# Wide and narrow matmuls of the up products, slice by slice in place of eight and eight

### What does this kernel compute?

```python
def conv_ffn(hn, w_up, conv_w, conv_b, w_down):
    u = dwconv(hn @ w_up, conv_w, conv_b)
    gate, val = jnp.split(u, 2, axis=-1)
    return (jax.nn.silu(gate) * val) @ w_down

def reference(...):
    ...
    h = h + g1 * mix_lat
    h = h + g2 * conv_ffn(rmsnorm(h, norm2_g[l]) * (1.0 + sc2) + sh2,
                          ffn_w_up[l], ffn_conv_w[l], ffn_conv_b[l], ffn_w_down[l])
    ...
    return rmsnorm(h, final_norm_g)
```

### What does the change do?

In `part`, one loop over the eight slices takes the place of two. Before, the eight wide matmuls of the product came first, then its eight narrow ones. Now each slice's wide matmul is followed by the same slice's narrow one. The `start` flag is written in another order and has the same value; `stop` and the signal stay on the last narrow matmul.

```diff
                 for k in range(HK):
-                    nc.tensor.matmul(halves, a[:, k, :], form(q, k)[1], start=(q in (0, 1, 3) and k == 0), stop=False,
+                    nc.tensor.matmul(halves, a[:, k, :], form(q, k)[1], start=(k == 0 and q in (0, 1, 3)), stop=False,
                                      skip_group_check=True)
-                for k in range(HK):
                     mm = nc.tensor.matmul(to[:, 0:HALF_T], b[:, k, :], form(q, k)[0], start=False, stop=(k == HK - 1),
                                           skip_group_check=True)
                 mm.then_inc(pq_ok, 1)
```

### Where does the old version spend its time?

How to read it: one execution, slowest core, us unless ns; L and a number is a source line. 1 busy time by engine, 2 the same in 40 slices (tenths; PEclk the granted TensorE clock), 3 DMA queues, 4 the chain that set the end, 5 groups by cost and what they waited for, 6 DMA issues and landing times.

```text
span 2588.0 us, 34753 instructions
## 1 busy us (share of the span) xinstructions
PE 2504.0 (97%) x12808; PEld 2056.3 (79%) x12808; DVE 1551.2 (60%) x1832; ACT 972.5 (38%) x1254; POOL 257.9 (10%) x327
## 2 busy tenths in 40 slices
PE   4999999999999898999999999999999999999997
PEld 2788888888756576888888888888888878888886
DVE  5545544474274236336788888888888853333345
ACT  3222222222334324224355555655555532222222
POOL 1000000000106223000001001001000010000000
PEclk8999999999999999999999999999999999999999
DMA  9855565786405455432566666666666562323223
GB/s 358 326 227 202 212 219 197 263 313 230 150 14 140 123 122 169 173 122 82 169 184 197 193 209 200 198 200 206 197 195 215 165 240 101 134 100 134 100 89 110
DMA packets 126357, 464.34 MB, mean 179 GB/s; under 512 B 19432, under 2 KB 39832, under 8 KB 95560
## 3 DMA queue, kind: packets, MB, share of 16 engines
q1 hardware_dynamic: 85088, 315.76, 34.5%
q0 software_dynamic: 27200, 130.23, 18.2%
q10 hardware_dynamic: 14000, 17.44, 1.9%
HBM read 425.14 MB, written 37.45 MB: 179 GB/s over the span
## 4 chain that ended last, share of the span: by engine, by line
PE 55%; DVE 2%; issue 1%; DMA 1%; ACT 1%; POOL 0%; SPq 0%; DVEq 0%; ACTq 0%; POOLq 0%
PE f_ps L2778 25%; PE f_late_ps L2834 8%; PE f_ps L2834 7%; PE f_late_ps L2837 4%; PE f_first_ps L2834 4%; PE f_ps L2837 3%; PE f_first_ps L2837 2%; DMA f_s<-in_w_up 1%; DVE h L2744 0%; PE f_late_ps L2802 0%; DVE f_lo L2421 0%; PE f_ps L2789 0%; DVE x_both L2600 0%; DVE f_u_lo L2459 0%; DVE h L2594 0%
## 5 line engine op out<-in xcount | busy, mean ns | idle before, releaser
L2206 ACT ACTIVATE f_hi<-f_raw 128x1024 fp32r<-128x1024 f32 x200 | 211.8, 1060 | 195.4 <-PE f_late_ps L2837 72.9
L2493 DVE TENSOR_TENSOR f_lo<-f_raw,f_hi 128x1024 fp32r<-128x1024 f32 x200 | 244.6, 1223 | 33.1 <-ACT f_hi L2206 33.0
L2778 PE MATMUL f_ps<-f_u_hi,f_hi 128*128 128x512 f32 x671 | 262.6, 391 | 1.5 <-DVE f_lo L2421 1.5
L2778 PE MATMUL f_ps<-f_u_hi,f_lo 128*128 128x512 f32 x671 | 262.6, 391 | 0.0
L2778 PE MATMUL f_ps<-f_u_lo,f_hi 128*128 128x512 f32 x671 | 262.5, 391 | 0.0
L2526 DVE SCALAR_TENSOR_TENSOR h<-f_ps,mod,h 128x512 f32<-128x512 f32 (+1 forms) x76 | 57.1, 751 | 318.0 <-PE f_ps L2778 318.0
L653 PE MATMUL i_ps<-hn,i_hi 128*128 128x512 f32 x608 | 237.5, 391 | 0.0
L2174 ACT ACTIVATE f_hi<-f_raw 128x1408 fp32r<-128x1408 f32 (+1 forms) x82 | 123.2, 1503 | 294.7 <-PE f_ps L2778 276.3
L2778 PE MATMUL f_ps<-x_both,f_hi 128*128 128x512 f32 x608 | 188.5, 391 | 1.8 <-PEq L1202 1.8
L647 PE MATMUL i_ps<-hn,i_hi 128*128 128x512 f32 x608 | 187.8, 390 | 0.0
L2421 DVE TENSOR_TENSOR f_lo<-f_raw,f_hi 128x1408 fp32r<-128x1408 f32 (+1 forms) x82 | 145.9, 1779 | 57.2 <-ACT f_hi L2174 56.8
(11 more groups left out here) (390 smaller groups left out, 5042.1 us busy)
## 6 DMA issues: line engine op xcount, KB each, us to landing
f_raw<-in_w_up SPq DMA_DIRECT2D x88, 1024.0 KB, 5.1
i_ring<-in_ada_rest POOLq DMA_DIRECT2D x64, 1024.0 KB, 5.3
f_raw<-in_w_down SPq DMA_DIRECT2D x64, 704.0 KB, 4.0
i_raw<-in_w_in SPq DMA_DIRECT2D x38, 1024.0 KB, 4.9
i_ring<-in_ada_first SPq DMA_DIRECT2D x32, 1024.0 KB, 7.3
f_s<-in_w_up SPq DMA_DIRECT2D x40, 512.0 KB, 7.6
f_raw<-in_w_up POOLq DMA_DIRECT2D x40, 512.0 KB, 5.5
f_s<-in_w_up POOLq DMA_DIRECT2D x40, 512.0 KB, 6.9
```

The lines of the kernel that those rows point to most:

```text
L2206: nc.scalar.activation(slot_of(w_hi, q), source(par, q), ACT.Copy).then_inc(bh_ok, 1)
L2493: nc.vector.tensor_tensor(slot_of(w_lo, q), source(par, q), slot_of(w_hi, q).bitcast(F32), ALU.subtract).then_inc(bl_ok, 1)
L2778: mm = nc.tensor.matmul(pt[s][:, :], m[:, k, :], v(k, slice(0, SEQ)), start=(k == 0 and n == 0), stop=(k == len(ks) - 1 and n == 2))
```

### What were the times without the change?

| what | us |
|---|---|
| median of 3 runs | 2588.55 (2587.79 to 2592.18) |
| the profiled execution | 2589.64 |
| its span, first to last instruction | 2588.0 |
| TensorE's matmuls busy | 2504.0 (97% of the span) |
| VectorE busy | 1551.2 (60%) |
| ScalarE busy | 972.5 (38%) |
| the seven products' stage | 1294.5 to 2084 us of the span |

### What did the forecast say?

The prediction took the stage of the seven products to be bound by TensorE's matmul rate; 2176 pairs at 4.2 ns more gave +9.1 us, so 2588.55 + 9.1 = 2597.7 us, range 2583.3 to 2612.3 us.

### What happened to the run time?

The edit hardly moved the run time (+0.27%).

| | before | after |
|---|---|---|
| median of 14 runs, us | 2588.21 | 2595.40 |
| lowest to highest, us | 2586.71 to 2593.15 | 2593.36 to 2599.43 |
| ratio of times, 95% interval | 1 | 1.0027 (1.0019 to 1.0035) |
| span of the profiled execution, us | 2588.0 | 2595.5 |

The changed kernel is 7.2 us slower. The forecast was 9.1 us, with the range from 5 us faster to 24 us slower. So the sign, the place and roughly the size were right.

A forecast was written before the change was run, and what follows sets the result against it.

The forecast's parts named there:

- The bound: Stage of the seven products: bound by the rate at which matmuls leave TensorE, 349.1 ns a pair before.
- Nothing else moves: Same matmuls, waits and signal; VectorE, ScalarE, SyncE and GpSimd keep their work, and nothing hides the cost.
- the long wait: TensorE's longest wait in the stage, to 1321.43 us, held by a low half from VectorE.
- The price of a pair: Wide and narrow in alternation: 353.3 ns against 349.1, over 2176 pairs +9.1 us.
- The first eight products: Those ahead of TensorE's longest wait: a few hundred ns more go into that wait, so they were left out.
- a clock that falls in this stage: Sign of being wrong; the granted clock was expected to stay at full in the stage of the seven products.
- The reason: A wide matmul's weight load has only the narrow one's 0.12 us to hide under; offered as what may be.
- The order costs nothing: Rival: a pair comes down to its parts, 346.7 ns; -5.2 us, 2583.3 us; chance 0.29.
- The rule of the Trainium skill: Matmuls leave warm at columns over 2.4 GHz plus 2.5 ns: 325 ns a pair in either order, no change.
- The gain of 340 ns a pair: Rival: every narrow matmul hides well behind a wide one; -19.8 us, 2568.8 us; chance 0.12.
- Each pair as the dearest: Rival: every pair costs 360 ns, from low weights or the same bank; +23.7 us, 2612.3 us; chance 0.12.

The follow-up runs named there:

- four and four: Changed kernel with four wide matmuls, then four narrow ones, twice in each product; 2593.88 us (median of 12), ratio to before 1.0014.
- two and two: Changed kernel with two wide matmuls and two narrow ones in turn within each product; 2587.64 us (median of 11), ratio to before 1.0000.
- turn about: Changed kernel with eight wide and eight narrow matmuls, narrow ones first in every second product; 2588.28 us (median of 11), ratio to before 0.9997.
- mixed: Changed kernel with groups of two for five products, of eight for the two reading `f_t_both`; 2590.06 us (median of 11), ratio to before 1.0007.
- one weight: Changed kernel with both matmuls of a slice on the high weights; 2604.58 us in one run.
- equal widths: Changed kernel with the second matmul of a slice made 512 columns wide like the first, on the low weights; 2826.39 us in one run.
- another bank: Changed kernel with its narrow matmuls writing into a bank that no product uses; 2596.39 us in one run.

### Why was the prediction right, and where it was not?

**The bound: right.** The time follows the start-to-start distance of TensorE's matmuls, as far as medians can tell. Two turns of after, four and four, two and two, turn about and mixed differ from before by +0.39, +0.14, -0.04, +0.01 and 0.00 us. Times 20 this is +7.8, +2.8, -0.8, +0.2 and 0 us, and the medians moved by +7.2, +5.1, -0.6, -0.5 and +1.8 (four and four +3.6 by its ratio), and what the turns say lies in the interval of each. The kernel with one weight, in its one run, is the exception, and the pace of its stage is not what made it long.

**Nothing else moves: right in the main.** In the steady stretch no wait and no engine took part. At the long wait some 1.5 us moved, of which below.

**The price of a pair: right in sum, mis-sized in its parts.** Forecast 353.3 ns, measured 352.7. The five products came out at the forecast to a tenth. That is in part luck: the nine pairs of the first stage happened to be three whole cycles of three, and the other differences that the prediction named (one weight tile, two banks, one run of 512 columns) happened not to matter. Its words that the weights differ within such a pair are wrong: they change from pair to pair. The two with `f_t_both` were mis-sized: they paid about 1 ns a pair, not 4.2. The prediction took one steady turn as a whole and didn't look at its products apart. Before, those two stood at 350.0 ns a pair against 348.8, and the run with equal widths shows that their wide matmuls are slow by themselves. So they had less to lose. That is most of the difference from +9.1 to +7.8.

**The first eight products: not borne out.** They were to go into the long wait and cost nothing. TensorE's wait for VectorE there is 4.5 us in place of 3.7, not shorter. The stage, from its first wide matmul to the first matmul behind it, grew by 8.9 us (1294.52 to 2083.90 before, 1291.62 to 2089.92 after), 1.3 more than the 7.6 of the pairs behind the wait. The rows around the end of the wait show where that lies, the first from before, the other two from after:

```profile
1325.87 2.03 PE L2834 MATMUL f_late_ps<-f_t_both,f_hi 128*128 128x512 f32 x8
...
1319.20 0.79 PE L2834 MATMUL f_first_ps<-f_t_both,f_hi 128*128 128x512 f32 x1 [4.53 <-DVE f_lo L2493]
...
1324.48 0.51 PE L2834 MATMUL f_late_ps<-f_t_both,f_hi 128*128 128x512 f32 x1
```

From the start of the stage to the end of the wait it takes 27.58 us (to 1319.20) in place of 26.91 (to 1321.43). And behind the wait, in which TensorE stood still, the clock is granted at 0.50, the lower of its two levels. Before, this held for the eight wide matmuls of the next product; after, for all sixteen of its matmuls. So this product takes 5.28 us in place of 4.44, and the granted clock from 1294.5 to 1334.5 us is 0.91 in place of 0.96. The prediction put both terms at nothing, and named a clock that falls in this stage as a sign of being wrong; they come to 1.5 us. (Another wait of TensorE, 0.8 us before, is 0.6 after.) Neither belongs to the order of the matmuls for certain: the two executions of two and two waited 4.5 and 3.9 us, and the alternating kernel with another bank was granted 0.96. So that the stage's 8.9 us comes so near to the forecast's 9.1 is luck.

**The reason: wrong.** The step that failed is "the load for a wide matmul has the narrow one's 0.12 us alone to hide under". The prediction offered this as what may be, and drew no number from it. A load does need some 0.11 us, and it does show when the narrow matmul is cut to 128 columns. At 256 each load starts with the matmul ahead and fits, at 384 it fits with room to spare, and yet 6.7 ns a pair remain. Equal widths take them away in the products with `x_both`. The bank and the second weights don't matter.

**The rivals.** "The order costs nothing" is out: 346.7 ns was not reached by any order. The rule of the Trainium skill that was put with it ("TensorE: Matmul & The Clock Gate", section "Back-to-back issue gap": columns over the clock plus a constant) gives 512 columns 215.8 ns by an estimate, and the runs have 226.9 and 233.8 for them. The section calls this the gap of an isolated matmul, and says that in a stream of loads and matmuls both set the spacing, so a stream like this one is not its case. The gain of 340 ns a pair is out too. "Each pair as the dearest", 360 ns, is out for alternation: one pair in three of the five products is like that.

**What stays open.** A change of width is needed for the extra in the five products, yet the extra does not count the changes: a product of eight pairs with four changes from narrow to wide costs less than one with two or with one, and one with eight costs most. So "each change costs 6.7 ns" is a description of full alternation and no law. What makes the extra is not known; the runs show only what it is not. Why alternation goes in a cycle of three, why short groups of two give back on the narrow matmuls what they lose on the wide ones, and why `f_t_both` is slower to stream than `x_both`, was not settled. The two operands differ in their place in memory and in the distance between their halves; no run here varied that alone.

### What carries over to other kernels?

Before reordering matmuls in a stage that TensorE bounds, look for a stretch of the same kernel that already has the new pattern and measure it from start to start: here nine pairs in the first stage gave the price of a pair to a tenth of a nanosecond in five products of seven, and to 0.6 ns over the whole turn, where the durations in the profile told nothing. Trust such a number more than the reason one finds for it; it took narrow matmuls of three widths, and a look at when each load starts, to see that the plausible reason was wrong. And split the steady turn by operand before multiplying, since two products in seven behaved otherwise.

### What did the runs show of the hardware that was not expected?

- 512 columns at full clock take 226.7 ns from start to start in a long run, 233 to 235 ns in groups of four and two, 0.24 us in the first pairs of full alternation, and 233.8 ns with the operand `f_t_both` among matmuls of equal width.
- In alternation the pairs take 0.35, 0.35 and 0.36 us, over and over, with other weights, banks and operands in the first stage as well.
- A matmul of 128 columns is not half the price of one of 256: about 114 ns in a run against 120, and in alternation a pair falls by 11 ns only (352.7 to 341.4). There the narrow matmul's load starts 0.11 us behind the load before it; with 256 columns each load starts with the matmul ahead.
- The price of grouping is not monotone: for two turns 39.50 us with groups of one, 39.07 with two, 39.25 with four, 39.11 with eight.
